# A decoder trunk on one core: two weight slabs instead of three in the tile-by-tile end before each norm

## The chip, the cores and the metric

The kernel runs on one core of a Trainium2 chip. The metric is the device time of one execution in microseconds (us). The core's engines work side by side and meet at semaphores: PE (TensorE, matrix products and transposes), DVE (VectorE), ACT (ScalarE), POOL (GpSimd) and SP (SyncE, which here only issues DMAs). PEld is PE's loading of stationary operands.

## The reference

Two residual layers over 512 positions of width 1024. Every mixer and every feed-forward block is wrapped in a norm:

```python
for layer in range(DEPTH):                       # DEPTH = 2
    if layer % 2 == 0:
        h = conv_sgu_mixer(x, ...)               # ends in (512 x 1024) @ w_out
    else:
        h = dilated_attention_mixer(x, positions, ...)   # ends in (512 x 1024) @ w_out
    x = layer_norm(DN_ALPHA * x + h, ln_g[layer, 0], ln_b[layer, 0])
    x = layer_norm(DN_ALPHA * x + swiglu(x, w_gate, w_up, w_down), ln_g[layer, 1], ln_b[layer, 1])
```

There are four norms, numbered e = 0 to 3: after the first mixer, the first feed-forward, the attention and the second feed-forward. The last one gives the output.

## The kernel before

**Tiles and slabs.** The 512 positions are four tiles of 128 (TILES = 4). Weights come in slabs of 128 x 1024 fp32 through a ring of four slots (RING = 4). SP loads a slab into `w_stage`, ACT copies it as the rounded high part into `w_hi` (`split_high`), POOL subtracts to get the low part `w_lo` (`split_low`), and each product on PE is three matmuls (high x high, high x low, low x high). A slab's `split_high` waits until the slab four places earlier has been used by PE (`w_used`); SP's next load into a slot waits for `w_lo_ready`. Each engine's queue is in program order, written out by hand.

**The accumulation ahead of a norm.** The last product before a norm sums over K slabs into eight PSUM banks, two for each tile of positions. For most slabs `whole_rows` runs one slab over all four tiles (24 matmuls). The last three slabs go in another order: `finish_tiles` takes tile 0 through all three slabs, then tile 1, and so on, so that tile 0 is done (`acc_done`) while the others still accumulate. Inside tile 3, behind the second of the three slabs, PE also transposes tile 0 of the normed x (`turn_x(e + 1, 0)`), and tile 1 behind the last slab.

**The norm of a tile i.** DVE `norm_in(i)` adds the residual and sums rows (L1274, L1277); ACT `root(i)` squares and takes the root (L985, L989); DVE `norm_scale(i)` forms the reciprocal and the shift (L1282, L1284); ACT `scale(i)` (L994); DVE `norm_gain(i)` (L1294); POOL `add_shift(i)` adds the norm's bias (L495, two halves); PE `turn_x(e + 1, i)` transposes (L596); ACT `high(i)` and DVE `low(i)` split the transposed tile (L975, L1262). Tile 3 takes a shorter way on DVE: `norm_short_gain` (L1300) and `norm_short_end` (L1309). For e = 3 there is no transposing and no next stage; the tiles are stored.

**The stage behind the norm.** `columns_behind_norm` waits for tiles 0 and 1 of the transposed x, runs the next stage's first two slabs over these two tiles (48 matmuls), transposes tiles 2 and 3, and goes on with the third slab. "following" is the number of the next stage's first slab; below it is f, the next ones f+1 to f+3. In ACT's norm the order was

```python
split(0); root(0); scale(0); root(1); scale(1); split(1); high(0); root(2); high(1); ...
```

and in POOL's norm

```python
split_low(f); add_shift(0); add_shift(1); split_low(f + 1); add_shift(2); split_low(f + 2); split_low(f + 3)
```

Of the kernel before, what the change touches and what calls it, by code (L numbers as in the profile page):

```python
# [22 lines left out]
CC = CONV_CH // P  # L23
SGU_GROUPS = 8
GROUP_CH = CONV_CH // SGU_GROUPS
HEADS = 8
# [6 lines left out]
KF = FFN // P  # L33
# [4 lines left out]
SHIFT_TILES = TILES - 1  # L38
SLAB = 1024
RING = 4  # L40


N_IN, N_OUT, N_UP, N_DOWN, N_ATT = 16, 8, 2 * KF, KF, 72
S_IN = 0
S_OUT0 = S_IN + N_IN
# [3 lines left out]
S_OUT1 = S_ATT + N_ATT  # L49
# [48 lines left out]
def trunk(nc, x, positions, ev_w_in, ev_conv_w, ev_conv_b, ev_conv_ln_g, ev_conv_ln_b, ev_sgu_ln_g,  # L98
# [3 lines left out]
    with ctx:  # L102
# [34 lines left out]
        with ExitStack() as s:  # L137
            mix_hi = sb("mix_hi", [P, KD, SEQ], F32R, s)
            mix_lo = sb("mix_lo", [P, KD, SEQ], F32R, s)
# [12 lines left out]
        with ExitStack() as s:  # L152
            ht_hi = sb("ht_hi", [P, KF, SEQ], F32R, s)
            ht_lo = sb("ht_lo", [P, KF, SEQ], F32R, s)
# [171 lines left out]
        def head_rows(head):  # L326

            return (ot_hi, ot_lo, head) if head < QUAD else (xt_hi, xt_lo, head - QUAD)
# [149 lines left out]
        @block.gpsimd  # L478
        def _(pool):
            pool.memset(ones[:, :], 1.0 / CONV_CH).then_inc(ones_set, 1)  # L480
            pool.memset(eps[:, :], EPS).then_inc(ones_set, 1)
            pool.memset(a_pad[:, :, 0:PAD], 0.0).then_inc(pad_set, 1)

            def split_low(slab, turns=0):

                pool.wait_ge(w_hi_ready, slab + 1 + RING * turns)
                pool.tensor_tensor(w_lo[slab % RING][:, :], w_stage[slab % RING][:, :],  # L487
                                   w_hi[slab % RING][:, :].bitcast(F32), ALU.subtract).then_inc(w_lo_ready, 1)

            def add_shift(e, i):  # L490

                for half in range(2):
                    xh = x_res[:, i, half * 512:(half + 1) * 512]
                    pool.wait_ge(x_gained, 2 * (e * SHIFT_TILES + i) + half + 1)
                    pool.tensor_tensor(xh, xh, norm_b[:, half * 512:(half + 1) * 512], ALU.add).then_inc(x_normed, 1)  # L495

            def norm(e, following):

                if e < 3:
                    split_low(following)  # L500
                add_shift(e, 0)
                add_shift(e, 1)
                if e < 3:
                    split_low(following + 1)
                    add_shift(e, 2)
                    split_low(following + 2)
                    split_low(following + 3)

            for slab in range(S_UP0):
                split_low(slab)  # L510
                for n, c, w in conv_taps(slab):
                    if w == dve_taps[c]:
                        continue
                    m = n - 1 - c
                    pool.wait_ge(tap_product, n + 1)
                    if m:
                        pool.wait_ge(tap_added, m)
                    pool.tensor_tensor(tap_sum[:, c, :], tap_sum[:, c, :], mixed[:, m % 2, :], ALU.add
                                       ).then_inc(tap_added, 1)
                    if w == CONV_WIDTH - 1:  # L520
                        pool.wait_ge(sum_begun, c + 1)
                        pool.wait_ge(tap_added, m + 1)
                        pool.tensor_tensor(acc[:, c, :], acc[:, c, :], tap_sum[:, c, :], ALU.add
                                           ).then_inc(chunk_summed, 1)
            norm(0, S_UP0)

            def feed_forward(up, down, e):
                with pool.Fori(1, N_UP // RING) as t:
                    for j in range(RING):
                        split_low(up + j, t)  # L530
                with pool.Fori(0, N_DOWN // RING) as t:
                    for j in range(RING):
                        split_low(down + j, t)
                for slab in range(down + N_DOWN // RING * RING, down + N_DOWN):
                    split_low(slab)
                norm(e, down + N_DOWN)

            feed_forward(S_UP0, S_DOWN0, 1)
            with pool.Fori(0, N_ATT // RING - 1) as t:
                for j in range(RING):  # L540
                    split_low(S_ATT + RING + j, t)
            for slab in range(S_OUT1, S_UP1):
                split_low(slab)
            norm(2, S_UP1)
            feed_forward(S_UP1, S_DOWN1, 3)

# [4 lines left out]
        def _(pe):  # L551
# [84 lines left out]
            for c in range(CC):  # L636
                slab = S_IN + 2 * c
# [12 lines left out]
            for s in range(4):  # L650
                slab = S_IN + 8 + s
# [20 lines left out]
            for c in range(CC):  # L672
                slab = S_IN + 12 + c
# [43 lines left out]
            def both_halves(slab, t_hi, t_lo, row, i, first, end):  # L717

                for half in range(2):
                    last = tokens(slab, 512 * half, 512, i + 4 * half, t_hi[:, row, :], t_lo[:, row, :], i, first, end)  # L720
                return last

            def whole_rows(slab, t_hi, t_lo, row, order=range(TILES), first=False, banks_read=None):

                slab_ready(slab)
                for n, i in enumerate(order):
                    if n == 2 and banks_read:
                        pe.wait_ge(*banks_read)
                    last = both_halves(slab, t_hi, t_lo, row, i, first, False)
                last.then_inc(w_used, 1)  # L730
# [5 lines left out]

            def finish_tiles(e, slab, t_hi, t_lo, row):

                for j in range(3):
                    slab_ready(slab + j)  # L740
                for i in range(TILES):
                    for j in range(3):
                        last = both_halves(slab + j, t_hi, t_lo, row + j, i, False, j == 2)
                        if i == TILES - 1:
                            last.then_inc(w_used, 1)
                            if j == 1 and e < 3:
                                turn_x(e + 1, 0)
                    if i < TILES - 1:
                        last.then_inc(acc_done, 1)
                if e < 3:  # L750
                    turn_x(e + 1, 1)

            for k in range(CC):
                pe.wait_ge(mixlo_set, CC + k + 1)
                if k == 0:
                    whole_rows(S_OUT0 + 4, mix_hi, mix_lo, 0)
            finish_tiles(0, S_OUT0 + 5, mix_hi, mix_lo, 1)

            def feed_forward(layer, up, down, e):
                done = layer * KF  # L760


                def product(slab, t, bank):
                    slab_ready(slab, t)
                    columns(slab, bank).then_inc(w_used, 1)

                columns_behind_norm(up, (0, 4, 1), e - 1)
                product(up + 3, 0, 5)
                with pe.Fori(1, N_UP // RING) as t:
                    for j in range(2):  # L770
                        pe.wait_ge(hid_set, done + 2 * t + j - 1)
                        product(up + 2 * j, t, j)
                        product(up + 2 * j + 1, t, 4 + j)


                for k in range(KF - 3):
                    pe.wait_ge(ht_set, done + k + 1)
                    if k == 0:
                        pe.wait_ge(hid_set, done + KF - 1)
                        whole_rows(down, ht_hi, ht_lo, 0, (2, 0, 3, 1), True, (hid_set, done + KF))  # L780
                    else:
                        whole_rows(down + k, ht_hi, ht_lo, k)
                pe.wait_ge(ht_set, done + KF)
                finish_tiles(e, down + KF - 3, ht_hi, ht_lo, KF - 3)

            feed_forward(0, S_UP0, S_DOWN0, 1)

# [157 lines left out]
            pe.wait_ge(o_set, 6)  # L945
            values(7, ps[2], ps[3])

            for k in range(HEADS - 3):
                pe.wait_ge(ot_set, k + 1)
                t_hi, t_lo, row = head_rows(k)  # L950
                if k == 0:
                    pe.wait_ge(o_set, HEADS - 1)
                    whole_rows(S_OUT1, t_hi, t_lo, row, first=True, banks_read=(o_set, HEADS))
                else:
                    whole_rows(S_OUT1 + k, t_hi, t_lo, row)
            pe.wait_ge(ot_set, HEADS)
            finish_tiles(2, S_OUT1 + HEADS - 3, *head_rows(HEADS - 3))
            feed_forward(1, S_UP1, S_DOWN1, 3)


# [3 lines left out]
        def _(act):  # L964
# [14 lines left out]
            def norm(e, following):  # L979
# [21 lines left out]
                def split(j):  # L1001
                    if e < 3:
                        split_high(following + j)

                split(0)
                root(0)
                scale(0)
                root(1)
                scale(1)
                split(1)  # L1010
                high(0)
                root(2)
                high(1)
# [178 lines left out]
            for turn in range(TURNS):  # L1192
# [20 lines left out]
                for k in range(V_SLABS):  # L1213
                    g, a = divmod(k, 4)
                    slab = v_slab(turn, k)
# [514 lines left out]
```

## Time and profile before

| what | value |
|---|---|
| time, median of 3 runs | 1447.7 us (1444.27, 1447.7, 1450.67) |
| time of the profiled execution | 1443.48 us |
| its span, first to last instruction | 1441.2 us |
| mean granted TensorE clock | 0.991 |
| PE busy | 1401.7 us, 97% of the span |
| DVE / ACT / POOL busy | 527.1 / 492.7 / 638.9 us |

The profiled execution is one run; 2.28 us of its time lie outside its span. Times in the views count from the start of the span. A view of waits lists who stood idle until whom; the chain of work is followed back from the last instruction, each step to what released it.

### The profile page before, as it was taken

The page shows a single profiled execution, that of the slowest core. Times are in us where ns is not written, and L with a number is a line of the kernel's source. Part 1 is how long each engine was busy: PE and PEld are TensorE (multiplying, and loading weights), DVE is VectorE, ACT ScalarE, POOL GpSimd, SP SyncE. Part 2 cuts the span into 40 slices and gives each one's busy share as a digit, 9 for nine tenths or more (in the row PEclk, how much of TensorE's full clock was granted, in tenths as well). Part 3 has the DMA queues.
Part 4 walks back from the last instruction along what each step waited for, and adds up shares of the span by engine and source line. Part 5 has one row for each costly group of instructions (what it writes and reads, how often), then busy time and mean ns, then how long its engine had stood idle before and what let it go on. Part 6 is the DMA issues. An engine that isn't in the chain of part 4 may idle for free.

```text
span 1441.2 us, 17188 instructions
## 1 busy us (share of the span) xinstructions
PE 1401.7 (97%) x6695; PEld 1189.8 (83%) x6695; DVE 527.1 (37%) x763; ACT 492.7 (34%) x741; POOL 638.9 (44%) x293
## 2 busy tenths in 40 slices
PE   7998999999999999999999999999999999999996
PEld 6875788888888878888898888899878888888885
DVE  4987611111140036666532665632161111110004
ACT  4464532322222243333323334333253222232123
POOL 5874544444344445333432333433254444444442
PEclk9999999999999999999999999999999999999998
DMA  9222233333422323232322322332123333243221
GB/s 282 77 86 73 59 107 98 102 88 101 133 93 97 102 59 88 74 88 88 105 86 73 88 78 69 89 117 87 54 63 104 87 102 101 88 131 103 88 73 59
DMA packets 175183, 134.75 MB, mean 93 GB/s; under 512 B 4198, under 2 KB 157562, under 8 KB 175129
## 3 DMA queue, kind: packets, MB, share of 16 engines
q1 hardware_dynamic: 175128, 133.98, 30.9%
q8 instruction: 39, 0.64, 0.2%
q14 instruction: 16, 0.12, 0.0%
HBM read 131.87 MB, written 2.10 MB: 93 GB/s over the span
## 4 chain that ended last, share of the span: by engine, by line
PE 84%; DVE 10%; ACT 3%; issue 1%; POOL 1%; DMA 0%; DVEq 0%; SPq 0%; POOLq 0%; ACTq 0%
PE pq L560 12%; PE pq L561 12%; PE pq L562 12%; PE ps L561 5%; PE ps L560 5%; PE ps L562 5%; DVE ps L1364 3%; PE ps L582 3%; PE ps L584 3%; PE ps L583 3%; PE pq L582 3%; PE pq L584 3%; PE pq L583 3%; PE pq L880 3%; PE pq L881 3%; PE pq L882 3%
## 5 line engine op out<-in xcount | busy, mean ns | idle before, releaser
L487 POOL TENSOR_TENSOR w_lo<-w_stage,w_hi 128x1024 fp32r<-128x1024 f32 x236 | 569.5, 2418 | 740.2 <-ACT w_hi L970 740.2
L560 PE MATMUL pq<-xt_hi,w_hi 128*128 128x512 f32 (+1 forms) x904 | 341.5, 378 | 9.7 <-DVE xt_lo L1262 5.7
L562 PE MATMUL pq<-xt_hi,w_lo 128*128 128x512 f32 (+1 forms) x904 | 338.4, 374 | 0.0
L561 PE MATMUL pq<-xt_lo,w_hi 128*128 128x512 f32 (+1 forms) x904 | 338.4, 374 | 0.0
L970 ACT ACTIVATE w_hi<-w_stage 128x1024 fp32r<-128x1024 f32 x236 | 246.1, 1054 | 255.0 <-PE ps L584 183.8
L560 PEld LDWEIGHTS pq<-xt_hi,w_hi 128*128 128x128 f32 x904 | 171.9, 190 | 40.2 <-DVE xt_lo L1262 7.5
L562 PEld LDWEIGHTS pq<-xt_hi,w_lo 128*128 128x128 f32 x904 | 172.1, 190 | 29.7
L561 PEld LDWEIGHTS pq<-xt_lo,w_hi 128*128 128x128 f32 x904 | 172.1, 190 | 29.0
L1526 DVE TENSOR_TENSOR hidden<-ps,hidden 128x512 f32<-128x512 f32 x44 | 30.4, 692 | 369.5 <-PE ps L562 369.5
L560 PE MATMUL ps<-xt_hi,w_hi 128*128 128x512 f32 (+1 forms) x368 | 140.3, 381 | 0.0
L561 PE MATMUL ps<-xt_lo,w_hi 128*128 128x512 f32 (+1 forms) x368 | 140.1, 381 | 0.0
L562 PE MATMUL ps<-xt_hi,w_lo 128*128 128x512 f32 (+1 forms) x368 | 140.0, 380 | 0.0
L1129 ACT ACTIVATE ht_hi<-hidden 128x512 f32 (+1 forms) x44 | 27.8, 633 | 200.4 <-DVE hidden L1526 200.4
L560 PEld LDWEIGHTS ps<-xt_hi,w_hi 128*128 128x128 f32 x368 | 69.7, 190 | 13.1
L562 PEld LDWEIGHTS ps<-xt_hi,w_lo 128*128 128x128 f32 x368 | 69.5, 189 | 13.1
L561 PEld LDWEIGHTS ps<-xt_lo,w_hi 128*128 128x128 f32 x368 | 69.6, 189 | 12.9
L1126 ACT ACTIVATE hidden<-pq 128x512 f32<-128x512 f32 x44 | 26.3, 599 | 131.7 <-PE pq L562 131.7
L1575 DVE TENSOR_TENSOR qk<-qk,norm_g 32x1024 f32<-32x1024 f32 x24 | 69.0, 2875 | 0.8
L582 PE MATMUL pq<-w_hi,ht_hi 128*128 128x512 f32 x176 | 68.6, 389 | 0.0
L584 PE MATMUL ps<-w_hi,ht_lo 128*128 128x512 f32 x176 | 68.5, 389 | 0.0
L583 PE MATMUL pq<-w_lo,ht_hi 128*128 128x512 f32 x176 | 68.5, 389 | 0.0
L584 PE MATMUL pq<-w_hi,ht_lo 128*128 128x512 f32 x176 | 68.5, 389 | 0.0
(237 smaller groups left out, 1953.2 us busy)
## 6 DMA issues: line engine op xcount, KB each, us to landing
w_stage<-in_od_w_qkv_dram SPq DMA_DIRECT2D x72, 512.0 KB, 3.8
w_stage<-in_ffn_w_gate_dram SPq DMA_DIRECT2D x44, 512.0 KB, 3.8
w_stage<-in_ffn_w_up_dram SPq DMA_DIRECT2D x44, 512.0 KB, 3.9
w_stage<-in_ffn_w_down_dram SPq DMA_DIRECT2D x44, 512.0 KB, 3.4
w_stage<-in_ev_w_in_dram SPq DMA_DIRECT2D x16, 512.0 KB, 6.2
w_stage<-in_ev_w_out_dram SPq DMA_DIRECT2D x8, 512.0 KB, 3.3
w_stage<-in_od_w_out_dram SPq DMA_DIRECT2D x8, 512.0 KB, 3.4
x_res<-in_x_dram SPq DMA_DIRECT2D x4, 512.0 KB, 5.9
```

The costliest lines, as they stand in the source:

```text
L487: pool.tensor_tensor(w_lo[slab % RING][:, :], w_stage[slab % RING][:, :], w_hi[slab % RING][:, :].bitcast(F32), ALU.subtract).then_inc(w_l ...
L560: pe.matmul(ps[bank][:, at], hi[:, k, :], xt_hi[:, k, at], start=(k == 0), stop=False)
L561: pe.matmul(ps[bank][:, at], hi[:, k, :], xt_lo[:, k, at], start=False, stop=False)
L562: last = pe.matmul(ps[bank][:, at], lo[:, k, :], xt_hi[:, k, at], start=False, stop=(k == KD - 1))
L582: pe.matmul(o, t_hi[:, tile * P:(tile + 1) * P], hi, start=first, stop=False)
L583: pe.matmul(o, t_hi[:, tile * P:(tile + 1) * P], lo, start=False, stop=False)
L584: return pe.matmul(o, t_lo[:, tile * P:(tile + 1) * P], hi, start=False, stop=end)
L880: pe.matmul(ps[bank][:, :], t_hi, hi, start=(a == 0 and n == 0), stop=False)
L881: pe.matmul(ps[bank][:, :], t_hi, lo, start=False, stop=False)
L882: last = pe.matmul(ps[bank][:, :], t_lo, hi, start=False, stop=(a == 3 and n == 1))
L970: act.activation(w_hi[slab % RING][:, :], w_stage[slab % RING][:, :], ACT.Copy).then_inc(w_hi_ready, 1)
L1575: dve.tensor_tensor(rows, rows, rot[0:ROT, :, :], ALU.add).then_inc(qk_set, 1)
```

## The change

`finish_tiles` takes the last two slabs tile by tile instead of the last three; the third-last slab is now one more `whole_rows`. The transposes of tile 0 stay one slab ahead of the end of tile 3, which is now behind its first slab. ACT splits slab f+1 right behind slab f, ahead of the norm's first root, and POOL makes its low part ahead of the norm's first `add_shift`.

```diff
+LAST = 2

 # POOL, norm
                 if e < 3:
                     split_low(following)
+                    split_low(following + 1)
                 add_shift(e, 0)
                 add_shift(e, 1)
                 if e < 3:
-                    split_low(following + 1)
                     add_shift(e, 2)

 # PE
             def finish_tiles(e, slab, t_hi, t_lo, row):
-                for j in range(3):
+                for j in range(LAST):
                     slab_ready(slab + j)
                 for i in range(TILES):
-                    for j in range(3):
-                        last = both_halves(slab + j, t_hi, t_lo, row + j, i, False, j == 2)
+                    for j in range(LAST):
+                        last = both_halves(slab + j, t_hi, t_lo, row + j, i, False, j == LAST - 1)
                         if i == TILES - 1:
                             last.then_inc(w_used, 1)
-                            if j == 1 and e < 3:
+                            if j == 0 and e < 3:
                                 turn_x(e + 1, 0)
...
-                if k == 0:
-                    whole_rows(S_OUT0 + 4, mix_hi, mix_lo, 0)
-            finish_tiles(0, S_OUT0 + 5, mix_hi, mix_lo, 1)
+                if k < CC - LAST:
+                    whole_rows(S_OUT0 + 4 + k, mix_hi, mix_lo, k)
+            finish_tiles(0, S_OUT0 + 8 - LAST, mix_hi, mix_lo, CC - LAST)
...
-                for k in range(KF - 3):
+                for k in range(KF - LAST):
...
-                finish_tiles(e, down + KF - 3, ht_hi, ht_lo, KF - 3)
+                finish_tiles(e, down + KF - LAST, ht_hi, ht_lo, KF - LAST)
...
-            for k in range(HEADS - 3):
+            for k in range(HEADS - LAST):
...
-            finish_tiles(2, S_OUT1 + HEADS - 3, *head_rows(HEADS - 3))
+            finish_tiles(2, S_OUT1 + HEADS - LAST, *head_rows(HEADS - LAST))

 # ACT, norm
                 split(0)
+                split(1)
                 root(0)
                 scale(0)
                 root(1)
                 scale(1)
-                split(1)
                 high(0)
```

## Rows read from the trace of the kernel before

**Rows 1.** The page, busy time, share of the span and instructions by engine.

```profile
PE 1401.7 (97%) x6695; PEld 1189.8 (83%) x6695; DVE 527.1 (37%) x763; ACT 492.7 (34%) x741; POOL 638.9 (44%) x293
```

**Rows 2.** PE's waits over the span: us in total, times, longest.

```profile
PE pq L560 <- DVE xt_lo L1262: 5.7, 2, 2.9
...
PE pq L560 <- issue: 2.9, 1, 2.9
...
PE ps L596 <- POOL x_res L495: 0.7, 3, 0.3
```

**Rows 3.** The chain of work through norm 1: start us, us, what.

```profile
523.44 1.31 DVE x_res L1274 x4
...
528.27 1.23 DVE x_res L1274 x4
...
534.72 1.23 DVE x_res L1274 x4
...
538.02 1.43 DVE shift L1284
...
543.41 3.29 DVE x_res L1300 x2
...
546.81 2.71 DVE x_res L1309
...
549.56 0.44 PE ps L596 x2
```

**Rows 4.** The chain of work through norm 3, to the last store's issue.

```profile
1417.63 1.31 DVE x_res L1274 x4
...
1437.49 0.66 DVEq L102
```

**Rows 5.** Timeline of PE in norm 3: last matmuls of tile 0 and tile 3.

```profile
1417.21 0.39 PE L584 MATMUL ps<-w_hi,ht_lo 128*128 128x512 f32 x1
...
1429.45 0.39 PE L584 MATMUL ps<-w_hi,ht_lo 128*128 128x512 f32 x1
```

**Rows 6.** Timeline of PE in norm 1; the bracket is idle time before.

```profile
540.75 0.36 PE L560 MATMUL pq<-xt_hi,w_hi 128*128 128x256 f32 x1 [2.91 <-issue]
...
543.18 0.41 PE L561 MATMUL pq<-xt_lo,w_hi 128*128 128x256 f32 x1
543.39 0.41 PE L562 MATMUL pq<-xt_hi,w_lo 128*128 128x256 f32 x1
...
545.31 0.28 PE L561 MATMUL pq<-xt_lo,w_hi 128*128 128x256 f32 x1
545.43 0.28 PE L562 MATMUL pq<-xt_hi,w_lo 128*128 128x256 f32 x1
...
549.56 1.32 PE L596 MATMUL ps<-ident,x_res 128*128 128x128 f32 x8 [0.46 <-DVE x_res L1309]
```

**Rows 7.** Windows: busy time by engine, then granted clock, DMA share, GB/s.

```profile
541.00:545.00 4.00, 4.00 (x23) 4.00 (x23) 3.85 (x9) 2.21 (x4) 2.22 (x2) 0.57 0.40 115
```

**Rows 8.** Timeline of DVE in norm 1: the shift of tile 0.

```profile
528.11 0.16 DVE L1284 TENSOR_TENSOR shift<-neg_mean,rstd 128x1 f32<-128x1 f32 x1
```

**Rows 9.** Timeline of POOL in norm 1.

```profile
530.42 2.93 POOL L495 TENSOR_TENSOR x_res<-x_res,norm_b 128x512 f32<-128x512 f32 x2 [7.54 <-DVE x_res L1294]
534.20 2.93 POOL L495 TENSOR_TENSOR x_res<-x_res,norm_b 128x512 f32<-128x512 f32 x2 [0.85 <-DVE x_res L1294]
537.07 2.36 POOL L487 TENSOR_TENSOR w_lo<-w_stage,w_hi 128x1024 fp32r<-128x1024 f32 x1
...
546.12 2.84 POOL L487 TENSOR_TENSOR w_lo<-w_stage,w_hi 128x1024 fp32r<-128x1024 f32 x1
```

**Rows 10.** Timeline of ACT in norm 1.

```profile
525.03 1.15 ACT L985 ACTIVATE xt_lo<-x_res,neg_mean 128x1024 fp32r<-128x1024 f32 x1 [4.62 <-DVE neg_mean L1277]
...
533.30 1.04 ACT L970 ACTIVATE w_hi<-w_stage 128x1024 fp32r<-128x1024 f32 x1
...
538.17 0.59 ACT L975 ACTIVATE xt_hi<-ps 128x512 fp32r<-128x512 f32 x1
```

## The prediction

> **What bounds the kernel now.** The page's busy times come first: PE is busy for 97% of the span [rows 1], so the time is PE's work plus the places where PE stands. PE's waits show few: 2.9 us three times at the first matmul behind a norm, two of them put down to `xt_lo` and one left unnamed, and some tenths at the transposes [rows 2]. So a change at the norms can win little, but it can lose whatever it adds to those waits. The chain of work through norm 1 says who holds PE there. It leaves PE when tile 0's sums are done (523.44) and comes back to PE at 549.56, when tile 3's normed values are transposed; between them stand only DVE and ACT, 26.1 us long [rows 3]. No step in it waits for tiles 1, 2 or 3 of the accumulation. Norms 0 and 2 show the same chain and the same 2.9 us. In norm 3 the chain from tile 0 runs to the last store: 1417.63 to 1437.49 [rows 4], while PE issues its last matmul at 1429.45 [rows 5]. So what starts each norm is tile 0, and the reader should ask of this change: when is tile 0 done?
>
> **The change part by part.** I count from the moment DVE starts on tile 0 (523.44 in norm 1).
>
> *Two slabs tile by tile.* PE's matmuls stay the same in number. In norm 3, 54 of them, three tiles of three slabs, lie between the end of tile 0 and the end of tile 3: 1417.21 to 1429.45, 0.2267 us each [rows 5]. A tile of three slabs is 18 matmuls, 4.08 us; one of two slabs is 12, 2.72 us. The accumulation's end stays where it is, so tile 0 is done 3 x 2.72 = 8.16 us ahead of it instead of 12.24 us: 4.08 us later. The chain needs tile 1 at 4.83 us (528.27 [rows 3]); it is done at 2.72. It needs tile 2 at 11.3 (534.72); it is done at 5.4. So the whole chain moves by 4.08 us, and nothing in it waits anew for PE.
>
> *PE's wait for tile 0's transposes.* PE reaches them 30 matmuls after tile 0, at 6.8 us. POOL's two additions for tile 0 run from 6.98 to 9.91 (530.42, 2.93 us [rows 9]), so PE now stands some 3 us inside tile 3. Behind it are six matmuls of tile 3 (1.36 us) and the transposes of tile 1. Tile 3 then ends at about 11.8 us, and DVE asks for it only at about 16. POOL's additions for tile 1 end at 13.69 (534.20, 2.93 us), as before in this count, and so do the transposes of tile 1. This wait costs nothing beyond the shift; without that cover each of its microseconds would count.
>
> *ACT's split of f+1, ahead of the first root.* Its slot is free when the third-last slab is used, at -2.72 us, and a split takes 1.04 us. Root 0, which is queued behind it, can start at 1.59 (525.03), and ACT idles 4.62 us ahead of it [rows 10]. No cost. *POOL's low part* follows from -1.6 to 0.8 us; `add_shift(0)` is queued behind it and starts at 6.98, with 7.54 us of idle time ahead of it [rows 9]. No cost. SP's load of f+5 starts earlier; PE shows no wait for a load here, so I set it to 0.
>
> *What leaves the norm.* POOL's low part of f+1 ran from 537.07 for 2.36 us, to 539.43 [rows 9]. DVE's shift of tile 2, one number a partition, started at 538.02 and took 1.43 us, to 539.45 [rows 3]; the same instruction for tile 0 took 0.16 us with POOL idle [rows 8]. DVE was held until POOL was through. With POOL idle there the shift ends 1.27 us sooner. The next step, DVE's low part of tile 1, then waits for ACT's `high(1)`: its second half runs 538.17 to 538.76 [rows 10], 15.3 us, so DVE's second half starts at about 15.5 instead of 16.5. I take 1.0 us of gain out of between 0 (something else of tile 1 is late) and 1.27 (all of it). ACT also loses its split of 1.04 us from this place (533.30 [rows 10]), but `high(1)` waits for root 2, which waits for DVE's sums of tile 2: nothing more.
>
> *Behind that.* The rest of DVE's chain keeps its pattern: the third addition of POOL is released by DVE itself, and its low part of f+2 (546.12, 2.84 us [rows 9]) follows it, holding up L1300 (3.29 us) and L1309 (2.71 us) as now [rows 3]. All of it moves 1.0 us up. PE restarts at 17.31 - 1.0 = 16.3 (540.75 before [rows 6]). Its 48 matmuls at 0.12 us (545.31 to 545.43) take 5.8 us, the transposes of tile 2 about 1.0: it asks for tile 3 at 23.1, which is there at 26.1 - 1.0 = 25.1. So DVE still decides, with 2.0 us in hand for PE.
>
> Sum: norms 0, 1 and 2 lose 4.08 - 1.0 = 3.1 us each, 9.2 us; norm 3 has no splits, so it loses 4.08 us. Together 13.3 us, between 3 x 2.8 + 4.1 = 12.5 and 4 x 4.08 = 16.3. Against the profiled execution's 1443.48 us that is 1456.8; its time is 4.2 us under the median of the runs, and on the median it is 1447.7 + 13.3 = 1461.0 us, which I forecast: 0.9% slower.
>
> **The clock.** In the stretch 541 to 545, just behind PE's 2.9 us of idling, the mean granted clock was 0.57 [rows 7]; matmuls of 256 columns came every 0.21 us (543.18 to 543.39) and 0.12 us later [rows 6], the levels of 1.2 and 2.4 GHz. That cost about 1.5 us (16 matmuls by 0.09), and it was hidden: PE still waited 0.46 us for tile 3. In the changed kernel PE stands more between 6.8 and 16.3 us, and 2.0 us are in hand, so the same loss stays hidden. The Trainium skill ("TensorE: Matmul & The Clock Gate", section "What's actually happening") calls the slow clock the default, which only activity lifts. By that rule the thinner work ahead of the restart makes a longer slow stretch, and the next rival is its price; the rows show one slow stretch behind one gap, and it ended while PE worked.
>
> **Rivals.**
>
> *PE becomes late at tile 3.* If twice as many matmuls as now run at the low clock, 32, they lose 32 x 0.09 = 2.9 us, 0.9 more than is in hand: three norms lose 2.8 us more, 1463.8. With all 48 it is 4.3 us, 2.3 over, 6.9 in all: 1467.9. For it: the longer idling. Against it: the stretch so far ended within 4 us.
>
> *Not slower: the accumulation's end, not tile 0, releases the norm.* If DVE's sums of tile 3 waited for PE, its end would not move, and three norms would win the 1.0 us of the port: 1447.7 - 3.0 = 1444.7, no change that can be told. It decides if tile 3 ends behind 16 us in my count; it should end at 11.8, or 13.2 if its six last matmuls run at half the clock. The chain, with no step of PE between 523.44 and 549.56, speaks against it.
>
> *Half of the shift is absorbed.* If POOL's low part of f+2 started behind L1309 instead of 0.7 us ahead of it (546.12 against 546.81), L1309's first half would take 0.7 us instead of 2.71. That gives 2.0 us back in each of three norms: 1461.0 - 6.0 = 1455.0, at the edge of what can be told. Against it: both are started by the same DVE step and move together.
>
> *The change doesn't do what it says.* If f+1 were not split ahead, for want of its load, ACT would stand with root 0 behind it. SP starts that load when POOL is through with slab f-3, more than 10 us ahead, so I give it little: each us would add one, 1461 to 1470.
>
> **How the numbers follow.** Chances: the forecast 0.70, PE late 0.13, half absorbed 0.07, not slower 0.06, not split ahead 0.04. The forecast's own range is 1456 to 1465: the bounds 12.5 and 16.3 on bases from 1444 to 1448. The range for 8 in 10 takes in the clock's bound above and half of the absorbing case below: 1453 to 1468. About 0.5%, 7.2 us, is what a measurement of this kernel can tell from no change; 1454.9 and more is slower. Slower gets the forecast, the late PE, the unsplit slab and a little of the absorbing case, less what the spread of runs can take from them: 0.86. The same: 0.11. Faster, which no case reaches by itself: 0.03.
>
> **What the profile would show.** Right: in each norm DVE's first step on tile 0 some 8.2 us ahead of what tile 3's last matmul would be without waits; a new wait of PE before tile 0's transposes, about 3 us in two pieces; the mean of L1284 down from three values to two (the 1.43 us ones gone); PE's restart about 16.3 us after tile 0; the last store 4.1 us later against the last matmul. Wrong: a shift of tile 2 still at 1.4 us; PE's wait for L1309 gone because PE is late, with slow matmuls ahead of it; ACT's first root later than 1.6 us after tile 0; or DVE's sums of tile 3 released by PE.

## The result, and the profile of the changed kernel

The changed kernel takes 1463.87 us (median of 4 runs, 1460.03 to 1467.16); the kernel before, run beside it, 1445.99 us (4 runs, 1443.7 to 1450.67). The ratio is 1.0125, 95% interval 1.01 to 1.0151: slower by 17.9 us on the medians, where 13.3 were forecast. 1463.87 lies inside the range on record (1453 to 1468), 2.9 us over the forecast of 1461.0.

The profiled execution took 1466.86 us, its span 1464.6 us against 1441.2. The page's busy line is the first place to look [rows 1]:

```profile
PE 1409.1 (96%) x6695; PEld 1195.3 (82%) x6695; DVE 528.0 (36%) x763; ACT 493.1 (34%) x741; POOL 638.6 (44%) x293
```

All instruction counts are the same. PE's busy time is 7.4 us up at equal work, so a part of it ran at a lower clock (mean granted clock 0.986, before 0.991); the rest of the 23.4 us is waiting. The waits of PE, as in [rows 2] (us in total, times, longest):

```profile
PE pq L597 <- POOL x_res L496: 6.3, 4, 2.0
PE ps L597 <- DVE x_res L1310: 6.1, 3, 2.1
...
PE pq L561 <- DVE xt_lo L1263: 3.7, 2, 1.8
PE pq L597 <- DVE x_res L1310: 2.4, 2, 1.9
...
PE ps L597 <- POOL x_res L496: 2.2, 5, 0.6
PE pq L561 <- issue: 1.9, 1, 1.9
```

(The changed kernel's lines are one further on: L1284 is L1285, L1309 is L1310, L596 is L597.) The restart behind a norm waits 1.8 to 1.9 us instead of 2.9, shorter by the 1.0 us that the forecast expects from the port. New and forecast is the wait for POOL's addition at L596/L597, which `turn_x` of tile 0 now meets. The wait for DVE's last halves of tile 3, L1310, is 8.5 us in total, where [rows 6] show 0.46 at such a place. The forecast had up to 2.0 us of it in a norm (its time in hand); a second wait in the same norm it did not have.

**One number per norm.** Everything in a norm can be counted from DVE's first step on tile 0 (norm 1: 523.44 in [rows 3]). These moments are read from DVE's timeline of each kernel's profiled execution; a step is the time from one norm's tile 0 to the next's, the last one to the end of the span:

| kernel | tile 0 of norm 0 | step 0 to 1 | 1 to 2 | 2 to 3 | 3 to end |
|---|---|---|---|---|---|
| before | 153.90 | 369.54 | 524.72 | 369.47 | 23.57 |
| changed | 158.97 | 372.55 | 533.49 | 376.04 | 23.55 |
| difference | +5.07 | +3.01 | +8.77 | +6.57 | -0.02 |

The forecast says +4.08 for the start, +3.1 for each of three steps and 0 for the last. The first step and the last are as forecast. At the start there is about 1.0 us more, ahead of the first norm, where no edit lies; a second trace of the same kernel (experiment 4) has tile 0 at 157.85, so this 1.0 us belongs to the one execution. The other excess over the forecast, 5.7 and 3.5 us, sits in two steps, and the timelines of norm 1 show where. DVE first (start, duration):

```profile
531.52 0.69 DVE L1275 SCALAR_TENSOR_TENSOR x_res<-x_res,pq 128x512 f32<-128x512 f32 x1 [20.53 <-PE ps L585]
...
546.07 0.16 DVE L1285 TENSOR_TENSOR shift<-neg_mean,rstd 128x1 f32<-128x1 f32 x1
...
553.81 5.41 DVE L1310 SCALAR_TENSOR_TENSOR x_res<-x_res,rstd,norm_b 128x512 f32<-128x512 f32 x2
```

POOL beside it, the low parts of f+2 and f+3:

```profile
553.12 2.81 POOL L488 TENSOR_TENSOR w_lo<-w_stage,w_hi 128x1024 fp32r<-128x1024 f32 x1
556.30 2.37 POOL L488 TENSOR_TENSOR w_lo<-w_stage,w_hi 128x1024 fp32r<-128x1024 f32 x1 [0.38 <-ACT w_hi L971]
```

And ACT, the high part of tile 2 and of f+3:

```profile
554.20 1.09 ACT L976 ACTIVATE xt_hi<-ps 128x512 fp32r<-128x512 f32 x2 [3.49 <-PE ps L597]
555.17 1.06 ACT L971 ACTIVATE w_hi<-w_stage 128x1024 fp32r<-128x1024 f32 x1
```

The pair of DVE's last halves takes 5.41 us. POOL's low part of f+2 holds up the first half, as before. Then POOL is free for 0.38 us, gets f+3 from ACT, and starts at 556.30, just as the first half ends: the second half stands until POOL is through at 558.67. In the kernel before the same low part of f+3 comes behind both halves (norm 1; the pair ran from 546.81 to 550.17, DVE's timeline). ACT splits f+3 behind the high part of tile 2, and so behind PE's transposes of tile 2. PE's timeline and POOL's:

```profile
548.07 1.04 PE L596 MATMUL ps<-ident,x_res 128*128 128x128 f32 x8
...
550.81 2.41 POOL L487 TENSOR_TENSOR w_lo<-w_stage,w_hi 128x1024 fp32r<-128x1024 f32 x1 [1.85 <-ACT w_hi L970]
```

There PE begins these transposes 1.26 us behind the start of the pair; in the changed kernel at 553.56 (PE's timeline below), 0.25 us ahead of it. The groups of DVE's lines show how often this happens. Before (xcount, busy us, mean ns):

```profile
L1309 DVE SCALAR_TENSOR_TENSOR x_res<-x_res,rstd,norm_b 128x512 f32<-128x512 f32 x10 | 12.9, 1327 | 0.2
...
L1284 DVE TENSOR_TENSOR shift<-neg_mean,rstd 128x1 f32<-128x1 f32 x11 | 7.1, 644 | 0.4
```

and changed:

```profile
L1310 DVE SCALAR_TENSOR_TENSOR x_res<-x_res,rstd,norm_b 128x512 f32<-128x512 f32 x10 | 17.0, 1739 | 0.2
...
L1285 DVE TENSOR_TENSOR shift<-neg_mean,rstd 128x1 f32<-128x1 f32 x11 | 3.2, 290 | 0.4
```

The shift lost its three values of 1.43 us, as forecast; the last halves grew by 4.1 us, 2.05 each in norms 1 and 2. What it does to PE in norm 1, PE's timeline:

```profile
540.21 0.98 PE L597 MATMUL pq<-ident,x_res 128*128 128x128 f32 x4 [1.99 <-POOL x_res L496]
541.43 1.11 PE L597 MATMUL ps<-ident,x_res 128*128 128x128 f32 x4 [0.25 <-POOL x_res L496]
...
542.77 0.63 PE L584 MATMUL pq<-w_lo,ht_hi 128*128 128x512 f32 x1
543.20 0.63 PE L585 MATMUL pq<-w_hi,ht_lo 128*128 128x512 f32 x1
...
547.74 0.36 PE L561 MATMUL pq<-xt_hi,w_hi 128*128 128x256 f32 x1 [1.87 <-issue]
...
553.56 1.03 PE L597 MATMUL ps<-ident,x_res 128*128 128x128 f32 x8
556.53 0.66 PE L597 MATMUL ps<-ident,x_res 128*128 128x128 f32 x4 [1.93 <-DVE x_res L1310]
...
559.28 1.11 PE L597 MATMUL ps<-ident,x_res 128*128 128x128 f32 x4 [2.09 <-DVE x_res L1310]
...
560.62 0.41 PE L563 MATMUL pq<-xt_hi,w_lo 128*128 128x256 f32 x1
560.83 0.41 PE L561 MATMUL pq<-xt_hi,w_hi 128*128 128x256 f32 x1
```

PE waits 1.93 us for the first half and 2.09 for the second, and behind them its matmuls come every 0.21 us. The windows show it (us of PE, PEld, DVE, ACT, POOL, then granted clock):

```profile
547.70:551.70 4.00, 3.96 (x33) 3.99 (x34) 3.85 (x8) 2.72 (x5) 1.92 (x2) 1.00 0.01 4
...
558.50:562.00 3.50, 2.72 (x13) 2.73 (x14) 3.21 (x5) 0.60 (x1) 0.17 (x1) 0.50 0.65 192
562.00:566.00 4.00, 4.00 (x27) 4.00 (x27) 0.00 (x0) 0.00 (x0) 0.00 (x0) 0.71 0.00 0
```

The low clock, which in [rows 7] lay in the two slabs ahead of tile 3, lies behind tile 3 here. Ahead of tile 3 its loss was hidden, since PE would have waited there. Behind it nothing hides it: 18 matmuls by 0.09 us are 1.6 us. With the 2.1 us of the held half that makes 3.7 us a norm, which is the excess of step 2 to 3 (3.5). The clock was low once more ahead of the restart, in tile 3's last matmuls behind the wait of 1.99 us (0.43 us apart at 542.77; granted clock 0.50 from 540.40 to 543.80). That cost nothing: tile 3 was done 13.1 us after tile 0 (the prediction has 13.2 for this case), and DVE asks for it at about 16.

The 2.0 us left over in step 1 to 2 stand later, in the attention: PE waits 2.26 us there in both kernels, but behind it the clock in a window of 4 us is 0.57 in the changed kernel and 1.00 before.

### The profile page after: what moved, and what is told of

The parts are those of the page before. It is cut to its first block, busy times and chain, and to the rows that moved or that the text cites. A ratio compares the mean times of both kernels' runs of the same rounds, so it can differ in the third digit from the quotient of the medians.

```text
span 1464.6 us, 17188 instructions
## 1 busy us (share of the span) xinstructions
PE 1409.1 (96%) x6695; PEld 1195.3 (82%) x6695; DVE 528.0 (36%) x763; ACT 493.1 (34%) x741; POOL 638.6 (44%) x293
## 4 chain that ended last, share of the span: by engine, by line
PE 84%; DVE 10%; ACT 2%; issue 1%; POOL 1%; DMA 1%; SPq 0%; DVEq 0%; POOLq 0%; ACTq 0%
PE pq L561 11%; PE pq L563 11%; PE pq L562 11%; PE ps L563 5%; PE ps L562 5%; PE ps L561 5%; DVE ps L1365 3%; PE ps L585 3%; PE ps L584 3%; PE ps L583 3%; PE pq L584 3%; PE pq L585 3%; PE pq L583 3%; PE pq L881 3%; PE pq L883 3%; PE pq L882 3%
## 5 line engine op out<-in xcount | busy, mean ns | idle before, releaser
L561 PEld LDWEIGHTS ps<-xt_hi,w_hi 128*128 128x128 f32 x368 | 69.3, 188 | 13.1
L1275 DVE SCALAR_TENSOR_TENSOR x_res<-x_res,pq 128x512 f32<-128x512 f32 x16 | 10.9, 681 | 171.9 <-PE ps L585 171.9
```

The source lines that it names most:

```text
L561: pe.matmul(ps[bank][:, at], hi[:, k, :], xt_hi[:, k, at], start=(k == 0), stop=False)
```

## The experiments

Two theories of the excess. *The collision*: PE runs the next stage's two slabs at full clock, so it asks for tile 2 early; ACT therefore splits f+3 early; POOL's low part then falls between DVE's last halves. The rival: the excess comes without the collision, from the new order of the splits or from the clock behind PE's longer idling. Times are medians, ratios against the kernel before on the same chip.

**1. Two slabs, with the splits in the old order.**

```diff
                     split_low(following)
-                    split_low(following + 1)
                 add_shift(e, 0)
                 add_shift(e, 1)
                 if e < 3:
+                    split_low(following + 1)
                     add_shift(e, 2)
...
                 split(0)
-                split(1)
                 root(0)
                 scale(0)
                 root(1)
                 scale(1)
+                split(1)
                 high(0)
```

> Two slabs in the tile-by-tile end, the splits of f+1 left where they were. If tile 0's end sets the chain, each of the four norms is 4.08 us later: 16.3 us over the kernel before, and DVE's shift of tile 2 still takes 1.4 us in three norms. If the late first split were what costs, this kernel would be faster than the changed one. If, beside that, POOL's low part of f+3 comes between the two halves of DVE's last step (L1310) where PE runs at full clock, 2 to 4 us more in each norm where it does: 1460 to 1470.

1466.59 us (1461.37 to 1469.56), ratio 1.0154 (1.0124 to 1.0183). Tile 0 of norm 1 follows 373.56 us after that of norm 0, 4.0 over before: without the split ahead nothing of the 4.08 us comes back. One of its three norms has the collision. In norm 1 26 matmuls ran at the low clock, PE came to tile 3 0.6 us late, and the step is 0.9 us over the 4.0: the prediction's first rival, here once.

**2. Held: POOL's low part of f+3 waits for DVE's last half.**

```diff
                     split_low(following + 2)
+                    pool.wait_ge(x_normed_end, 2 * (e + 1))
                     split_low(following + 3)
```

> The changed kernel, with POOL waiting for both halves of DVE's last step of tile 3 before its low part of f+3. If the excess over my sum (about 10 us in the profiled execution) comes from POOL's low part of f+3 taking the port between the two halves, no half of L1310 is longer than 3 us, PE's second wait for L1310 (2.1 us, in norms 1 and 2) is gone and the slow matmuls behind it too: 13 us over the kernel before, about 1458, with its runs close together. If the excess is the chip's clock whatever the order, it stays at 1460 to 1467.

1459.4 us (1457.94 to 1460.29), ratio 1.0101 (1.0084 to 1.0118): 14.6 us over the kernel before, near the forecast's 13.3. The steps are +3.0, +4.5 and +4.5, and no pair of last halves takes 5.4 us. The 1.4 to 1.5 us left in two steps are the low clock behind the wait for tile 3, which stays. PE's timeline and the window behind it in norm 1:

```profile
556.12 1.39 PE L598 MATMUL ps<-ident,x_res 128*128 128x128 f32 x8 [1.92 <-DVE x_res L1311]
```

```profile
557.00:559.00 2.00, 2.00 (x12) 2.00 (x11) 2.00 (x4) 1.01 (x2) 2.00 (x1) 0.56 0.80 236
```

**3. Two slabs in norm 3 alone, all else as before.**

```diff
+                n = 2 if e == 3 else 3
-                finish_tiles(e, down + KF - 3, ht_hi, ht_lo, KF - 3)
+                finish_tiles(e, down + KF - n, ht_hi, ht_lo, KF - n, n)
```

> The kernel before, with two slabs instead of three in norm 3 alone; norms 0 to 2 untouched. If the chain from tile 0 sets the end there, from DVE's first step on tile 0 to the end of the span stays 23.6 us and the end comes 4.08 us later against PE's last matmul: +4 us, 0.3%. If PE's end or the stores set it, 0.

1448.84 us (1447.4 to 1454.73), ratio 1.003 (1.0017 to 1.0042): +4.0 us. The span is 3.9 us longer, tile 0 of norm 3 comes 4.1 us later against that of norm 2 (373.59 against 369.47), and from there to the end it is 23.52 us, as before. The shift of 4.08 us is measured by itself.

**4. The changed kernel once more.** It is profiled again, to see which norms have the collision.

> The changed kernel as it is, once more. If the excess depends on whether PE is quick or slow behind the restart, each norm whose profile shows two long halves of L1310 costs 2 us and more over my 3.1 us, and one that does not is at 3.1 us; the time goes with the number of such norms (1458 with none, about 1463 with one, 1467 with two). If it is a slower chip, all norms are slower alike.

1464.86 us (1464.25 to 1467.1), ratio 1.0144 (1.0127 to 1.0161). The steps are +7.3, +3.0 and +7.3: the collision is in norms 0 and 2 now, and norm 1 costs the forecast's 3.0. So it isn't a fixed place in the program; each norm can have it or not.

**5. The kernel before with the port kept free for the shift of tile 2.** POOL waits for DVE's count of shifts.

```diff
+                    pool.wait_ge(ln_scale, SHIFT_TILES * e + 3)
                     split_low(following + 1)
                     add_shift(e, 2)
```

> The kernel before, but POOL starts its low part of f+1 only when DVE's shift of tile 2 is done. Theory of the port: in norms 0 to 2 the shift of tile 2 falls from 1.43 to 0.16 us and tile 3's first half is ready about 1.0 us sooner (25.1 instead of 26.1 us after tile 0), so PE restarts about 1.0 us sooner and the time falls by 3.0 us if nothing else binds. Rival, the collision: POOL's later low parts (f+2, f+3) move about 2 us later against DVE's last two halves; if that of f+3 slips between them, each norm where it does loses about 2.1 us and the clock's loss behind it, and the time is the same or up to 5 us longer.

1444.57 us (1441.54 to 1447.75), ratio 0.9998 (0.9985 to 1.0011). Five of the twelve runs lie between 1441.54 and 1442.24, 3 us under the kernel before; the other seven between 1444.52 and 1447.75. The traced one is of the first sort and has no collision; steps 0 to 1 and 2 to 3 are 1.05 us shorter, step 1 to 2 is 0.5 longer (the attention's clock, below). The 1.0 us of the port is real, but not all runs keep it; none of the upper runs has a trace.

**6. Four slabs in norm 3 alone.** As experiment 3, with n = 4.

> The kernel before with four slabs tile by tile in norm 3 alone. Theory: norm 3 is bound by DVE's chain from tile 0, which starts 4.08 us sooner, until DVE's sums of tile 3 have to wait for PE's last matmul (about 1429.9 instead of DVE's own 1432.25 in the kernel before): a gain of about 2.3 us. Rival, the chain from tile 0 alone decides: 4.1 us. Rival, the end of the accumulation is what counts: 0.

1448.23 us (1447.42 to 1452.03), ratio 1.0026 (1.0015 to 1.0037): slower, against all three expectations. PE's timeline of the accumulation's end tells why:

```profile
1416.50 0.47 PE L583 MATMUL pq<-w_hi,ht_hi 128*128 128x512 f32 x1 [3.72 <-POOL w_lo L488]
```

`finish_tiles` asks for all its slabs before it begins, and with four of them it begins a slab earlier, before the last one's low part is there: 3.7 us. With a ring of four slots ACT can split the fourth slab only when the last `whole_rows` has used its slot (ACT at 1412.88), and POOL's low part follows (1414.02, 2.34 us). Behind this wait eight matmuls come every 0.43 us instead of 0.227 (+1.6), and DVE then waits 0.61 us for tile 1 and 1.51 for tile 2 (tile 0 to end: 25.96). 3.7 + 1.6 + 2.4 against a gain of 4.08 are +3.6; measured were +3.8.

**7. Both POOL waits (2 and 5), and four slabs in norm 3.**

> The kernel before with three edits: POOL's low part of f+1 behind DVE's shift of tile 2, POOL's low part of f+3 behind DVE's last half of tile 3, and four slabs tile by tile in norm 3 alone. Theory: 1.0 us from each of three norms and 2.3 us from norm 3, together 5.3 us less; without the three norms' part, because the clock's loss behind PE's waits is laid open by as much as the port gives, 2.3 us less. Rival: holding f+3 back makes the next stage's fourth slab late, 1 to 2 us a norm, and the whole is no gain.

1446.37 us (1443.29 to 1447.22), ratio 1.0008 (0.9999 to 1.0017): the same wait of 3.7 us for `w_lo` eats the gain of the port. In norm 0 of its trace the low clock behind tile 3 also took back what the port gives (step 0 to 1: 0.3 us longer, not 1.0 shorter).

**8. The kernel before with f+3 held, as in experiment 2.**

> The kernel before, but POOL's low part of f+3 waits for DVE's last half of tile 3. In the trace of the kernel before f+3 starts behind that half anyway. Theory: the same time as before within 1 us, and no run near 1450 if those runs come from f+3 slipping between the two halves. Rival: waiting costs the next stage its fourth slab, 1 us or more a norm, 1447 or more.

1443.35 us (1442.89 to 1445.03, 11 runs), ratio 0.9993 (0.9984 to 1.0002). The median is the same; but of the 31 runs of the kernel before beside it three took 1447.59 to 1450.79, and none of these 11 is over 1445.03. By itself that can be chance. Over experiments 1 to 12 together 12 of 71 runs of the kernel before took more than 1447 us, seven of them 1447.12 to 1448.1 and five 1450.7 to 1451.3; of the 33 runs of it with f+3 held (8, 9 and 11) none did. That fits one or two collisions that the kernel before has now and then, though no such run has a trace; experiment 6, whose norms 0 to 2 are those of the kernel before, shows one in its norm 1 (a pair of 5.41 us).

**9. The kernel before with both POOL waits.**

> The kernel before with POOL's low part of f+1 behind DVE's shift of tile 2 and its low part of f+3 behind DVE's last half of tile 3; three slabs everywhere. Theory (the 1.0 us of each norm is real and the collision takes it away in some runs): about 1441.5, all runs at the lower end of the port kernel's (1441.5 to 1447.8). Rival (the early restart lays open PE's wait for tile 3 and the clock's loss behind it, about 1.4 us in a norm, also without the collision): 1443 to 1445, as before.

1441.96 us (1441.46 to 1442.89, 11 runs), ratio 0.9978 (0.9969 to 0.9987). The upper runs of experiment 5 are gone, as the collision theory says, and the gain of 2.9 us stands. Norm 1 on DVE, the shift of tile 2 and the last halves:

```profile
537.13 0.16 DVE L1286 TENSOR_TENSOR shift<-neg_mean,rstd 128x1 f32<-128x1 f32 x1
...
544.87 3.35 DVE L1311 SCALAR_TENSOR_TENSOR x_res<-x_res,rstd,norm_b 128x512 f32<-128x512 f32 x2
```

**10. Held (2), and PE's wait for tile 3 filled with sixteen transposes.**

```diff
                     elif e:
+                        if half == 0:
+                            for c in range(16):
+                                pe.transpose(ps[2 if e == 2 else 5][:, c % 4 * P:(c % 4 + 1) * P],
+                                             ident[:, :], ident[:, :])
                         pe.wait_ge(x_normed_end, 2 * (e - 1) + half + 1)
```

> The changed kernel with f+3 held back (1459.4 before this edit) and sixteen transposes of the identity into a bank that nobody reads, ahead of PE's wait for tile 3: they fill the 1.9 us that PE stands there. Theory (the clock that falls behind this wait costs 1.4 us in each of two norms): the granted clock behind tile 3's transposes stays at 1.00, each norm costs 3.0 us, and the time is 2 to 3 us less, 1456.5 to 1457.5, the forecast's own sum. Rival (the clock is set by the whole norm's idling, not by this last wait): the slow stretch stays, 1459 to 1460, or longer if PE is late with its transposes.

1460.53 us (1458.3 to 1462.78), ratio 1.0102 (1.0084 to 1.012): not the 2 to 3 us of gain. It tells nothing of the price, because in all three norms of its trace, that of its slowest run, the low clock lay in the two slabs already. PE's timeline of norm 2:

```profile
1084.91 0.35 PE L564 MATMUL ps<-xt_hi,w_lo 128*128 128x256 f32 x1
...
1088.49 1.91 PE L597 MATMUL ps<-ident 128*128 128x128 f32 x16
1090.23 0.60 PE L601 MATMUL pq<-ident,x_res 128*128 128x128 f32 x4
```

There was no wait left to fill here: PE comes to its sixteen transposes 25.5 us after tile 0 (1063.02) and is through 27.2 after it, where tile 3 was ready at 25.0. Of the 2.2 us on the path 0.5 are PE's own delay by the slow slabs and 1.7 the transposes.

**11. Both POOL waits on the kernel before, and ten such transposes.**

> As the kernel before with both POOL waits, and ten transposes of the identity ahead of PE's wait for tile 3. Theory: 1441.0 to 1441.5 in all runs, 3 us less than before. Rival: the ten transposes make PE late by up to 0.9 us in a norm whose two slabs ran at the low clock: 1442 to 1444.

1441.65 us (1440.7 to 1442.64, 11 runs), ratio 0.9972 (0.996 to 0.9985), the fastest of all, but not apart from experiment 9 by its interval. In its norm 2 the two slabs ran at full clock, the ten transposes left 0.85 us of the wait for tile 3, and the clock stayed up behind it too; windows over the two slabs and behind tile 3:

```profile
1063.60:1067.60 4.00, 3.98 (x33) 3.98 (x34) 3.85 (x8) 2.75 (x5) 2.91 (x3) 1.00 0.42 125
1072.40:1076.40 4.00, 3.92 (x32) 3.69 (x33) 3.07 (x6) 2.48 (x3) 2.42 (x1) 1.00 0.46 135
```

**12. The changed kernel with more work: twelve transposes ahead of tile 2's.** They make PE ask later; no wait is added or moved.

```diff
                     if j == 1:
+                        for c in range(12):
+                            pe.transpose(ps[5][:, c % 4 * P:(c % 4 + 1) * P], ident[:, :], ident[:, :])
                         turn_x(e + 1, 2)
```

> The changed kernel as it is, with twelve transposes of the identity (1.3 us) into a bank that nobody reads, ahead of the next stage's transposes of tile 2. Nothing else is moved and no wait is added. Theory (a PE that asks for tile 2 early, 22.0 us after tile 0 instead of 23.5, is what makes ACT split f+3 early and POOL slip between DVE's last two halves): with PE asking at 23.4 us or later POOL's low part of f+3 comes behind both halves in every norm, the pair of DVE's last halves takes 3.4 us instead of 5.4, and the kernel gets faster by added work: 1457 to 1460 instead of 1464 to 1466, the loss against the forecast's sum being the 0.8 us by which PE is late where its two slabs ran at the low clock. Rival (PE's time behind the restart decides by itself): 1.3 us more in each norm, 1466 to 1469.

1461.38 us (1460.64 to 1462.01), ratio 1.011 (1.0082 to 1.0138). No norm has the collision; POOL's low part of f+3 in norm 2 comes late, DVE's pair having begun at 1084.58 and taken 3.36 us:

```profile
1083.88 2.84 POOL L488 TENSOR_TENSOR w_lo<-w_stage,w_hi 128x1024 fp32r<-128x1024 f32 x1
1090.89 2.41 POOL L488 TENSOR_TENSOR w_lo<-w_stage,w_hi 128x1024 fp32r<-128x1024 f32 x1 [4.17 <-ACT w_hi L973]
```

The rival's 1466 to 1469 is out; 1461.38 is also over the expected 1457 to 1460. In all three norms the low clock lay in the slabs, 16 to 25 matmuls long, and the added transposes then made PE late: norms 0 and 2 cost 1.4 us over the 3.0. The medians, 1463.87 and 1464.86 for the changed kernel, lie above, but the ratios' intervals overlap: that the added work makes it faster is likely, not shown. Nor does this trace test the lever: in norms whose slabs run at the low clock PE asks late without the added work too, and the table below has no collision there.

**All norms together.** In the timelines of all 14 traces I counted, for each of the norms 0 to 2, the 256-column matmuls that came more than 0.18 us apart, in the two slabs ahead of tile 3 and behind tile 3. S: ten or more in the slabs (and at most two behind); T: seven or more behind tile 3 (and at most one in the slabs); c: DVE's last pair took 5.4 us.

```
kernel                          norm 0  norm 1  norm 2
before                            S       S       S
changed                           S       T c     T c
1  two slabs alone                S       S       T c
3  two slabs in norm 3            S       S       S
4  changed, again                 T c     S       T c
5  port                           S       S       S
6  four slabs in norm 3           S       T c     S
12 changed, later ask             S       S       S
with f+3 held:
2  changed + hold                 S       T       T
7  port + hold + four             T       S       T
8  before + hold                  S       S       S
9  port + hold                    S       S       S
10 changed + hold + 16            S       S       S
11 port + hold + 10               S       S       none
```

The first block is the argument: whenever the two slabs ran at full clock the collision came (6 of 6), and whenever they didn't, it did not (0 of 18). In all six POOL's low part of f+3 begins 2.74 us after PE's transposes of tile 2, and 0.08 to 0.11 us ahead of DVE's second half. Held, it came in none of 18, though the slabs ran at full clock in five of them. So the hold shows what the collision costs; that an early PE starts it is read from this order of times, as no run made PE late in a norm with fast slabs.

## Why the prediction was right, and what it missed

**The shift of 4.08 us:** right, by itself in experiment 3 (+4.0), and in each norm. The chain from tile 0 decides; from tile 0 to the end of norm 3 it is 23.5 to 23.6 us for three slabs and for two.

**The 1.0 us of the port:** right. The shift of tile 2 fell from 1.43 us [rows 3] to the 0.16 us of an idle POOL [rows 8], tile 3's first half was ready 25.01 us after tile 0 (25.1 forecast), PE restarted after 16.22 us (16.3 forecast). Experiment 1, without the split ahead, lost the whole 4.0, and experiment 9 gains 2.9 us by the port and the hold alone. The Trainium skill ("SBUF — State Buffer", section "Who interferes with whom") calls the port that DVE and GpSimd share an exclusive lock; the traces agree: a shift of one number a partition took 1.43 us beside POOL's low part and 0.16 without it.

**ACT's and POOL's splits ahead of the norm at no cost:** right; root 0 starts 1.59 us after tile 0 (533.11), as worked out, and PE's new waits for tile 0's transposes (1.99 and 0.25 us in norm 1) stayed beside the chain.

**The term that was mis-sized** is the norm's tail: "the rest of DVE's chain keeps its pattern ... All of it moves 1.0 us up", and of the low clock "the same loss stays hidden". Three norms at 3.1 us were forecast. Measured was 3.0 in a norm whose two slabs ran at the low clock, 4.5 where they ran at full clock and f+3 was held (experiment 2), and 6.6 to 7.3 where f+3 collided. The changed kernel's trace adds up: 13.1 by the forecast's terms as measured (4.08 and three times 3.0), 5.8 and 3.6 of excess in norms 1 and 2, 1.0 ahead of norm 0, together 23.4 us.

I had the 2.0 us in hand for PE right (1.93 measured), but took them for spare. They are a wait of their own, at the end of which the clock can fall, and an early PE is what starts f+3 early through ACT's `high(2)`. My first rival let PE become late; the loss came from PE being early. That it gave 1463.8 (three times its own 0.9 are 2.7, so 1463.7), next to the measured 1463.87, is a coincidence: in all six norms of the changed kernel's two traces it is PE that waits for tile 3, by 0.44 us or more. The rival "half of the shift is absorbed" looked at the same pair of instructions, POOL's low parts and DVE's last halves, but only at f+2 and only for a gain; f+3, the next in POOL's queue, was not costed.

**The number is in part luck.** The sum stood on a base of 1447.7, the median of three runs. The 71 later runs of the same kernel have medians of 1444.4 to 1444.9 in their four groups; on those the sum gives 1457.7 to 1458.2, some 6 us under the 1463.87 and 1464.86 of the changed kernel, and not the 2.9 of the record.

**What stays open.** Which of the two places runs at the low clock: the slabs ran at full clock in 7 of the 18 norms traced with two slabs everywhere (the changed kernel and experiments 1, 2, 4, 10 and 12), and in 4 of the 24 with three slabs there (11's norm 2 among them). The Trainium skill ("TensorE: Matmul & The Clock Gate", section "What's actually happening") says that the window in which the clock's monitor looks at activity is free-running and is not reset when a kernel starts. That the same kernel had S, T, T in one execution and T, S, T in another agrees with it; no run here shows the cause. The low clock in tile 3's last matmuls goes with it, without deciding it: 11 of those 18 norms had it, and of these 6 had fast slabs; of the 7 without it one had. The two other runs of the changed kernel, near 1460, have no trace; a single collision would give about that. And the low clock in the attention, about 2 us in norm 1's step of the changed kernel, was not tried by itself; the traces of experiments 5 and 9 have some of it too (0.72 and 0.68 behind the same wait of 2.26 us), and there step 1 to 2 loses 0.5 and 0.6 us where it should gain 1.0.

## What to carry to other kernels

When a change moves an engine earlier, ask what the earlier engine releases and whether that transfer or operation now falls into a gap of a pair of instructions on the critical chain; follow the other engines' queues to their next entry, not only to the one that moves. A wait that hides a slow clock is part of the budget: take it away in one place, and the slow stretch can turn up behind the next wait, where nothing hides it. Where the runs of one kernel spread by several us, trace more than one execution and look for an event that happens in some norms and not in others. A wait that fixes the order can be what makes a shorter chain pay: the port's 1.0 us a norm left the median where it was in experiment 5 and gave 2.9 us in experiment 9, with f+3 held.

## What the runs showed of the hardware that was not expected

- Two DVE instructions one behind the other didn't keep the port between them: POOL's low part, started at 556.30 while DVE's first half was ending, went ahead of the second half, which had nothing else to wait for, and held it about 2.1 us (pair 5.41 instead of 3.36). It was so in all six norms where POOL came that early.
- In 41 of 42 norms traced one stretch, and only one, of the matmuls from the restart on, in the two slabs and just behind tile 3, ran at the low clock: behind PE's wait at the restart (1.8 to 2.9 us) or behind its wait for tile 3 (1.9 us or more). The one norm without had its wait for tile 3 filled down to 0.85 us.
- A wait of 3.72 us in the midst of full-speed 512-column matmuls (experiment 6) cost 1.6 us more behind it: granted clock 0.60 in the 4 us that followed.
